# Expert weights loaded in halves, with the further blocks' loads and gathers placed ahead

## The diff under test

Gate and up weights of each block are loaded as two halves over the contraction (k of 0 to 3, and 4 to 7), in the order gate 0, up 0, gate 1, up 1, down. TensorE waits for each half by itself and signals each half as used (`gu0`, `gu1`). The further blocks signal on the same semaphores as the regular ones: the load for further block j waits for block 30 (j = 0) or for further block j-1. Their rows are transposed one block ahead, between the gate and up matmuls and the transposes of the hidden values; the rows behind the last further block, which nobody uses, are transposed as well.

```diff
-            def expert_load(l, e_expr, u, before=None, y_before=None, y="y"):
+            def expert_load(l, e_expr, u, before=None, y_before=None):
...
-                if before is not None:
-                    sp.wait_ge(sem(f"gu_{l}"), before)
-                sp.dma_start(parts[0], gate_rows[:, row, :, :]).then_inc(sem(f"wgu_{l}_{u}"), 16)
-                sp.dma_start(parts[1], up_rows[:, row, :, :]).then_inc(sem(f"wgu_{l}_{u}"), 16)
+                for g in range(2):
+                    if before is not None:
+                        sp.wait_ge(sem(f"gu{g}_{l}"), before)
+                    sp.dma_start(parts[0][:, :, g:g + 1, :], gate_rows[:, row, g:g + 1, :]).then_inc(sem(f"wgu{g}_{l}_{u}"), 16)
+                    sp.dma_start(parts[1][:, :, g:g + 1, :], up_rows[:, row, g:g + 1, :]).then_inc(sem(f"wgu{g}_{l}_{u}"), 16)
...
-                sp.wait_ge(sem(f"gu_{l}"), EXPERTS - 1)
-                sp.wait_ge(sem(f"y_{l}"), EXPERTS - 1)
-                sp.sem_inc(sem(f"ov_y_{l}"), GRANT)
                 with sp.If(n_ov > 0), sp.Fori(0, n_ov) as j:
                     e = sp.value_load(route[0:1, bass.ds(j + 1, 1)], min_val=0, max_val=EXPERTS - 1)
-                    sp.wait_ge(sem(f"ov_hid_tr_{l}"), j + GRANT)
-                    expert_load(l, e, 0, None, j + GRANT, "ov_y")
+                    used = j + (j + OVERFLOW) // (OVERFLOW + 1) + EXPERTS - 1
+                    expert_load(l, e, 0, used, used)
...
             def gate_up(...):
-                pe.wait_ge(sem(f"wgu_{l}_{u}"), nth * 32 + 32)
                 for k in range(KD):
+                    if k % 4 == 0:
+                        pe.wait_ge(sem(f"wgu{k // 4}_{l}_{u}"), nth * 32 + 32)
                     for h in range(2):
...
-                ins.then_inc(sem(f"gu_{l}"), 1)
+                    if k % 4 == 3:
+                        ins.then_inc(sem(f"gu{k // 4}_{l}"), 1)
...
                 down(l, 1, last // 2, last)
+                x_transposes(l, 0, EXPERTS // 2, EXPERTS)
                 pe.wait_ge(sem("route_dve"), 4 * l + ROUTED)
                 n_ov = pe.value_load(route[0:1, 0:1], min_val=0, max_val=OVERFLOW)
-                pe.sem_inc(sem(f"ov_hid_tr_{l}"), GRANT)
                 with pe.If(n_ov > 0), pe.Fori(0, n_ov) as j:
-                    x_transposes(l, 0, j + EXPERTS // 2, j + EXPERTS)
                     gate_up(l, 0, j + EXPERTS // 2, j + EXPERTS)
-                    hid_transposes(l, j + EXPERTS, "ov_hid_tr")
-                    down(l, 0, j + EXPERTS // 2, j + EXPERTS, "ov_y")
+
+                    x_transposes(l, 0, j + EXPERTS // 2 + 1, j + EXPERTS + 1)
+                    hid_transposes(l, j + EXPERTS)
+                    down(l, 0, j + EXPERTS // 2, j + EXPERTS)
```

More of the change, by code:

```diff
@@ L328, in expert_load @@
                          for lo in (0, UP, DOWN)]
-                if before is not None:
-                    sp.wait_ge(sem(f"gu_{l}"), before)
-                sp.dma_start(parts[0], gate_rows[:, row, :, :]).then_inc(sem(f"wgu_{l}_{u}"), 16)
-                sp.dma_start(parts[1], up_rows[:, row, :, :]).then_inc(sem(f"wgu_{l}_{u}"), 16)
+                for g in range(2):
[3 more added lines that the diff above has]
+                    sp.dma_start(parts[1][:, :, g:g + 1, :], up_rows[:, row, g:g + 1, :]).then_inc(sem(f"wgu{g}_{l}_{u}"), 16)
                 if y_before is not None:
-                    sp.wait_ge(sem(f"{y}_{l}"), y_before)
+                    sp.wait_ge(sem(f"y_{l}"), y_before)
                 sp.dma_start(parts[2], down_rows[:, row, :, :]).then_inc(sem(f"wd_{l}_{u}"), 16)
@@ L378, in moe_loads @@
                     sp.dma_start(area[:, M_QK:AREA].rearrange("p (k n) -> p k n", k=KD), mlstm_rows[:, :, 0:qk]).then_inc(sem("w_qk"), 16)
-                sp.wait_ge(sem(f"y_{l}"), EXPERTS)
-                sp.wait_ge(sem(f"ov_y_{l}"), n_ov + GRANT)
+                sp.wait_ge(sem(f"xb_used_{l}"), EXPERTS + 1)
+                sp.wait_ge(sem(f"y_{l}"), n_ov + EXPERTS)
                 sp.wait_ge(sem("z_whole"), l + 1)
@@ L780, in x_transposes, with gate_up, hid_transposes @@
                 ins.then_inc(sem(f"xb_used_{l}"), 1)
-            def gate_up(l, u, nth, b, x=None):
+            def gate_up(l, u, nth, b):
                 pe.wait_ge(sem(f"xbT_{l}"), b + 1)
                 pe.wait_ge(sem(f"hid_{l}"), b)
-                pe.wait_ge(sem(f"wgu_{l}_{u}"), nth * 32 + 32)
                 for k in range(KD):
+                    if k % 4 == 0:
+                        pe.wait_ge(sem(f"wgu{k // 4}_{l}_{u}"), nth * 32 + 32)
                     for h in range(2):
                         ins = pe.matmul(ps[64 * h:64 * h + 64, 0, :].rearrange("p (m n) -> p m n", m=2),
-                                        xbT[u if x is None else x][:, k % 4, k // 4, :],
+                                        xbT[u][:, k % 4, k // 4, :],
                                         w_gu(u)[:, :, k, h * 256:(h + 1) * 256], start=(k == 0), stop=(k == KD - 1))
-                ins.then_inc(sem(f"gu_{l}"), 1)
-            def hid_transposes(l, b, done="hid_tr"):
+                    if k % 4 == 3:
+                        ins.then_inc(sem(f"gu{k // 4}_{l}"), 1)
+            def hid_transposes(l, b):
                 pe.wait_ge(sem(f"hid_{l}"), b + 1)
@@ L800, in hid_transposes, with down @@
                     ins = pe.transpose(ps[:, 6, r * P:(r + 1) * P], units[:, r, :], ident)
-                ins.then_inc(sem(f"{done}_{l}"), 1)
-            def down(l, u, nth, b, done="y"):
+                ins.then_inc(sem(f"hid_tr_{l}"), 1)
+            def down(l, u, nth, b):
                 pe.wait_ge(sem(f"wd_{l}_{u}"), nth * 16 + 16)
@@ L812, in down @@
                                         w_dn(u)[:, k, half * 512:(half + 1) * 512], start=(k == 0), stop=(k == 3))
-                ins.then_inc(sem(f"{done}_{l}"), 1)
+                ins.then_inc(sem(f"y_{l}"), 1)
             def moe(l):
@@ L1170, in sigmoid, with take_hid @@
                 def sigmoid(b):
-                    act.wait_ge(sem(f"gu_{l}"), b + 1)
+                    act.wait_ge(sem(f"gu1_{l}"), b + 1)
                     act.activation(sig, ps[:, 0, 0:256], ACT.Sigmoid).then_inc(sem(f"sig_{l}"), 1)
-                def take_hid(b, done="hid_tr", nth=None):
-                    act.wait_ge(sem(f"{done}_{l}"), b + 1 if nth is None else nth)
+                def take_hid(b):
+                    act.wait_ge(sem(f"hid_tr_{l}"), b + 1)
                     act.activation(hidT, ps[:, 6, 0:256].rearrange("p (r h s) -> p r h s", r=2, h=2), ACT.Copy)\
@@ L1200, in moe @@
                 step(EXPERTS - 1, 1, last=True)
+                take_x(EXPERTS, 0)
                 act.wait_ge(sem("route_dve"), 4 * l + ROUTED)
@@ L1203, in moe @@
                 with act.If(n_ov > 0), act.Fori(0, n_ov) as j:
-                    take_x(j + EXPERTS, 0)
                     sigmoid(j + EXPERTS)
-                    take_hid(j + EXPERTS, "ov_hid_tr", j + 1 + GRANT)
+                    take_x(j + EXPERTS + 1, 0)
+                    take_hid(j + EXPERTS)
             def mlstm_take(job):
@@ L1668, in moe, with hidden @@
             def moe(l):
-                def hidden(b, done="hid_tr", nth=None):
+                def hidden(b):
                     dve.wait_ge(sem(f"sig_{l}"), b + 1)
-                    dve.wait_ge(sem(f"{done}_{l}"), b if nth is None else nth)
+                    dve.wait_ge(sem(f"hid_tr_{l}"), b)
                     dve.tensor_tensor(hid, sig, ps[:, 0, 0:256], ALU.mult).then_inc(sem(f"silu_{l}"), 1)
@@ L1675, in hidden, with take_y @@
                     dve.tensor_tensor(hid, hid, ps[:, 0, 256:512], ALU.mult).then_inc(sem(f"hid_{l}"), 1)
-                def take_y(b, u, nth, done="y", y=None):
-                    dve.wait_ge(sem(f"{done}_{l}"), b + 1 if y is None else y)
+                def take_y(b, u, nth):
+                    dve.wait_ge(sem(f"y_{l}"), b + 1)
                     if nth is not None:
@@ L1700, in moe @@
                 with dve.If(n_ov > 0), dve.Fori(0, n_ov) as j:
-                    hidden(j + EXPERTS, "ov_hid_tr", j + GRANT)
-                    dve.wait_ge(sem(f"z_stored_{l}_0"), j * 16 + 16 * (EXPERTS // 2))
-                    take_y(j + EXPERTS, 0, None, "ov_y", j + 1 + GRANT)
+                    hidden(j + EXPERTS)
+                    take_y(j + EXPERTS, 0, j + EXPERTS // 2)
             def mlstm_gates():
```

## The program it belongs to

```python
affinity = sigmoid(xf @ router_w)                 # 512 tokens, 32 experts in 4 groups
group = argmax(sum of the 2 best in each group)   # then the 2 best experts in that group
weight = aff / aff.sum(-1)                        # of the two chosen
hid = silu(xb @ w_gate[e]) * (xb @ w_up[e])       # w_gate, w_up: 1024 x 512
out = (hid @ w_down[e]) * weight                  # w_down: 512 x 1024
x = x + g_f * (out of the first choice + out of the second)
```

## The kernel as it stood

| | |
|---|---|
| median of 3 runs | 2007.36 us (2002.59 to 2011.32) |
| profiled execution | 2005.52 us, span 2003.4 us |
| TensorE busy | 1572.5 us (78%) |
| gate and up matmuls (L790) | 552.2 us in 2144 records, that is 67 blocks |
| idle before them, ended by the load of `w_up` | 229.4 us |
| down matmuls (L811) | 241.6 us |
| loaded in all | 536.99 MB read from HBM |

### One profiled run, no edit

How to read it: one execution, slowest core, us unless ns; L and a number is a source line. 1 busy time by engine, 2 the same in 40 slices (tenths; PEclk the granted TensorE clock), 3 DMA queues, 4 the chain that set the end, 5 groups by cost and what they waited for, 6 DMA issues and landing times.

```text
span 2003.4 us, 18453 instructions
## 1 busy us (share of the span) xinstructions
PE 1572.5 (78%) x6631; PEld 714.6 (36%) x6631; DVE 620.0 (31%) x1201; ACT 346.2 (17%) x862; POOL 229.5 (11%) x305
## 2 busy tenths in 40 slices
PE   1797799997777878788763999989587787887782
PEld 0444556654322222222221454454432222222220
DVE  5675579876100000001004344052410000010012
ACT  0213268721101000000001011140110000000000
POOL 1100000001211111111112000100211111111110
PEclk9998669997889988888886899999598988999897
DMA  9642300057699999999968532140489999999986
GB/s 334 225 163 84 116 1 2 1 168 283 239 399 395 414 408 394 411 406 409 416 255 317 198 127 99 50 156 9 177 345 406 406 400 404 413 414 408 403 330 249
DMA packets 124228, 542.67 MB, mean 271 GB/s; under 512 B 20410, under 2 KB 57563, under 8 KB 72724
## 3 DMA queue, kind: packets, MB, share of 16 engines
q1 hardware_dynamic: 113300, 525.22, 66.3%
q0 software_dynamic: 10880, 16.82, 2.3%
HBM read 536.99 MB, written 23.86 MB: 280 GB/s over the span
## 4 chain that ended last, share of the span: by engine, by line
PE 54%; DMA 34%; DVE 6%; SPq 2%; issue 1%; ACT 1%; POOL 1%; PEldq 0%; DVEq 0%; PEld 0%; POOLq 0%; ACTq 0%
DMA area<-in_moe_w_up 31%; PE ps L790 15%; PE ps L811 6%; PE ps L882 6%; PE ps L750 6%; PE ps L623 5%; PE ps L865 3%; PE ps L708 3%; PE ps L721 2%; PE ps L737 2%; DMA ada_bias<-in_ada_b 1%; DVE hn L1375 1%; PE ps L611 1%; DVE ada_acc L1330 1%; PE ps L934 1%
## 5 line engine op out<-in xcount | busy, mean ns | idle before, releaser
L790 PE MATMUL ps<-area,hT 128*64 128x512 f32 x2144 | 552.2, 674 | 229.4 <-DMA area<-in_moe_w_up 229.4
L790 PEld LDWEIGHTS ps<-area,hT 128*64 128x64 f32 x2144 | 166.3, 155 | 569.1 <-issue 333.5
L1673 DVE TENSOR_TENSOR hT<-hT,ps 128x256 f32<-128x256 f32 x67 | 28.2, 421 | 839.8 <-ACT hT L1172 839.8
L811 PE MATMUL ps<-area,hT 128*64 128x512 f32 x1072 | 241.6, 592 | 2.6 <-issue 1.6
L1172 ACT ACTIVATE hT<-ps 128x256 f32<-128x256 f32 x67 | 25.7, 383 | 742.4 <-PE ps L790 742.4
L811 PEld LDWEIGHTS ps<-area,hT 128*64 128x64 f32 x1072 | 77.4, 137 | 152.8 <-issue 152.8
L882 PE MATMUL ps<-area,hT 128*128 128x512 f32 x256 | 113.4, 599 | 0.0
L750 PE MATMUL ps<-area,hT 128*128 128x512 f32 x256 | 110.4, 593 | 1.2 <-ACT hT L1260 0.8
L623 PE MATMUL ps<-area,hT 128*128 128x512 f32 (+1 forms) x256 | 104.9, 567 | 3.2 <-ACT hn L1063 2.2
L513 POOL COPY row_cur<-slot_row 128x1 int32 (+1 forms) x67 | 13.0, 194 | 809.2 <-DVE hn L1682 809.2
L1682 DVE TENSOR_TENSOR hn<-ps,arena 128x512 f32<-128x512 f32 x67 | 46.3, 691 | 155.1 <-PE ps L811 155.1
(11 more groups left out here) (271 smaller groups left out, 1571.4 us busy)
## 6 DMA issues: line engine op xcount, KB each, us to landing
area<-in_moe_w_gate SPq DMA_DIRECT2D x67, 2048.0 KB, 14.4
area<-in_moe_w_up SPq DMA_DIRECT2D x67, 2048.0 KB, 18.9
area<-in_moe_w_down SPq DMA_DIRECT2D x67, 2048.0 KB, 10.7
ada_buf<-in_ada_w SPq DMA_DIRECT2D x21, 1536.0 KB
arena<-in_ada_w SPq DMA_DIRECT2D x11, 1536.0 KB
area<-in_mlstm_w_in SPq DMA_DIRECT2D x3, 4096.0 KB, 14.4
area<-in_nsa_w_in SPq DMA_DIRECT2D x8, 920.0 KB, 14.8
area<-in_nsa_cmp_w SPq DMA_DIRECT2D x2, 2048.0 KB, 11.9
```

The source lines that it names most:

```text
L790: ins = pe.matmul(ps[64 * h:64 * h + 64, 0, :].rearrange("p (m n) -> p m n", m=2), xbT[u if x is None else x][:, k % 4, k // 4, :], w_gu(u ...
L811: ins = pe.matmul(ps[64 * half:64 * half + 64, 4, :], hidT[:, k % 2, k // 2, :], w_dn(u)[:, k, half * 512:(half + 1) * 512], start=(k == 0 ...
```

## Measured

New time over old: 0.9739, so faster.

The changed kernel takes 1954.24 us (median of 4 runs, 1949.67 to 1956.98) against 2005.36 us before: ratio 0.9739, 95% interval 0.9713 to 0.9764, that is 47 to 58 us less. The 2005.36 us are the median of 4 runs, one more than in the table of the time before.

A forecast was written before the change was run, and what follows sets the result against it. Weight loads were taken to bound the regular blocks, and loads in series with the work the ends of the layers. Regular blocks 8, layer 0's end 17, layer 1's end 10: 2007.4 - 8 - 17 - 10 = 1972 us, range 1956 to 1988 us.

The forecast's parts named there:

- The ends of the layers: Further blocks: loads in series with work; issuing them earlier saves about 17 us in layer 0, 10 us in layer 1.
- The transposes of rows that nobody uses: Further blocks: the unused rows' gather stands ahead of the hidden transposes, so layer 0's second wait goes only partly, some 6 us.
- regular blocks at 3 us: Regular blocks: earlier loads join a hardly ever empty queue, so only 0.3% of roughly 950 us, about 3 us.
- 3 us for the first block of each layer: First block of each layer: TensorE works while little is queued, so earlier loads save some 3 us.
- a half that is *used* earlier: Regular blocks: using a half earlier lets the next load be issued earlier; about 8 us together with each layer's first block.
- The way to a slower kernel: Regular blocks: two TensorE stops per block prolong the low clock, 1 us more each, 2040 us; slower by over 0.5%: 0.03.

## Afterwards

### Why the prediction was right in direction and at the ends of the layers, and wrong in the regular blocks

- **The outcome.** Forecast were 1972 us (1956 to 1988) and faster at 0.93; measured were 1954.24 us against 2005.36 us, ratio 0.9739 (0.9713 to 0.9764). The direction was right. The time lies just below the range, and the gain of 51 us is larger than the 35 us that were summed.
- **The main cause** is earlier requests for weights, in two places: 28 us at the ends of the layers, where the load of a further block no longer waits for TensorE's last regular block, and 20 us in the 64 regular blocks, where the DMA queue ran dry behind the latest of these requests. Before, the next load was asked for 12.2 us (median) behind the arrival of a block's gate and up weights, and with the change 7.1 us; what the DMA engines lost between 580 and 980 us fell from 14.9 to 6.0 us.
- **The ends of the layers: right.** I had put layer 0 at 17 us and layer 1 at 10 us; they came to 17.5 us (49.1 to 31.6) and 10.8 us (25.7 to 14.9). The 10 us of idle before the first further block's matmuls became 0.88 us, and they ran in 7.09 us and not in 8.5. The transposes of rows that nobody uses, which wait for their gather, held TensorE up as forecast, for 2.16 us in layer 0, but only for 0.33 us in layer 1, where the sum left some 2 us for it. With the new order at the ends alone, weights whole, the kernel took 1982.27 us (ratio 0.9899), and the ends came to 52.7 us of both layers; the halves took off the last 6 us.
- **The step that failed: regular blocks at 3 us.** I read two DMA queues that were 95.0% and 4.7% busy, with one slice below nine tenths, as having 0.3% to give. The measured gain in the regular blocks is 20 us of 1012. A busy share near one did not mean full: it counts the time that packets take, and stretches at full rate show 1.01 to 1.02. The rate in the same view told it: 407 GB/s in the mean, where its full slices have 420 and more, is 3 to 4% of some 950 us, about 30 to 35 us to be had at most. Between 750 and 775 us the rate fell to 26 GB/s, beside a request that came 12.8 us behind the arrival of the weights.
- **The second wrong term: 3 us for the first block of each layer**, 6 us in all, from loads asked for some 3 us sooner there. (3 and 6 make 9 us, and I had written about 8 for all regular blocks.) With the release at the second half alone those loads go out 8.7 us behind the first gate matmul in layer 0 and not 5.5, and yet the regular blocks took 992.4 us against 992.3. One profiled execution of each can't show less than a microsecond or two, but not 6 us.
- **Which part of the loading by halves did it.** I had written that a half that is *used* earlier lets the next load go out earlier. Halves do two things, start TensorE earlier and release their place earlier, and only one counts. With the early release taken away the kernel took 1957.74 us (0.9771, interval 0.9738 to 0.9803, which overlaps the changed kernel's), with the early start taken away 1976.59 us (0.9868). SyncE issues in order and stands at the down load, so what frees it is the end of the down matmuls, and the early start moves that by some 3.5 to 5 us: only 16 gate and up matmuls are left behind the last byte, and these mostly run at the full clock.
- **Early work or early request?** With loads in the changed kernel asked for 4.3 us later and TensorE left alone, the kernel took 1968.29 us (0.9822), at the same granted clock of 0.94. With whole loads and no early start, but the down matmuls ahead of the gate and up matmuls, it took 1956.06 us (0.9757). Both say request; the second brings back all of the regular blocks' gain (992.8 us). The first gave back only half of it, 9.8 us, which alone would leave room for another share of the early start; the swap, which has no early start, leaves none that is needed.
- **Late means some 12 us here, and it comes with the low clock.** In the kernel before, blocks whose next request came 10.6 us behind the arrival of their weights lost no DMA time, and those at 12.6 to 13.5 us lost 1.4 us each. The first had run their 32 gate and up matmuls in 7.1 us after 1.9 us of idle, the others in 9.6 us after 5.2 us. Of 52 blocks, the changed kernel with later requests has only 7 behind 12 us, and they make some 6 of the 8 us by which its DMA engines lost more there than in the changed kernel: most of its requests were later, but not late enough to cost much. I had named the low clock as a risk of the change, and not as a cost of the kernel before. How much of the 20 us is the clock's alone was not tested.
- **The way to a slower kernel** that I named, TensorE at the low clock for longer because it stops twice per block, did not come: the granted clock between 580 and 980 us rose from 0.89 to 0.94.
- **A part of the distance in the traces is chance.** The profiled execution of the changed kernel, 1949.67 us, was its fastest; it reached the first gate matmul 6.1 us sooner than before, and the profiled executions of eight kernels, alike up to there but for the weight loads, vary there by 8.6 us.

### What to carry to other kernels

Where loads bound a kernel with two places, look at the time from the arrival of the last weights to the next request, and compare it with what is still queued: here up to 15 us of loads were queued, a request at 10.6 us lost nothing and one at 13 us lost 1.4 us. Look at the latest requests and not only at the median, and at TensorE's clock in their blocks. Read the rate of the stretch against that of its best slices, and not the busy share. Find the wait at which the issuing engine really stands, as only what moves that wait helps; swapping two groups of matmuls did here in the regular blocks what halves and new semaphores did, with one line.

### What the runs showed of the hardware

- **Transfers end raggedly.** The queue before was emptying from 762 us on, and the up weights were taken at 766.23: for some 4 us the rate was between 26 and 249 GB/s, while the load was not complete. The Trainium skill, in DMA: Bandwidth & Descriptors, section "Why a DMA increments its semaphore by 16 and not by 1", says that a transfer runs on up to 16 engines that finish independently and that the semaphore counts them. This trace agrees: it shows the share falling step by step (6, 2, 0, 0 tenths) ahead of the landing, and of 761.8 to 765.8 us its DMA view has 16 packets under 512 B (4 bytes each), 15 of them by 763.8 us and the last behind 765.4 us:

```profile
DMA packets 77, 0.50 MB, mean 125 GB/s; under 512 B 16, under 2 KB 16, under 8 KB 16
```

  Read by that section, they are the 16 engines' counts, and the last engine was done some 3.9 us behind the first. An engine that is done early can only go on with the next load if it was asked for by then, which would be why 12 to 13 us can be too late though the loads queued then, up to 6.3 MB, take 15 us at 420 GB/s. No run tested this step by itself.
- **The same 32 router matmuls of layer 0 took 3.66 or 6.87 us.** In the changed kernel the granted clock was 1.00 between 468 and 480 us (2.4 GHz). In the kernel before it was 0.66 in the mean between 470 and 488 us, as it fell to the lower level, 1.2 GHz, at 475.6 us, and in the changed kernel only at 480.1 us. TensorE had just stood idle for about 2 us in both (1.81 and 2.18 us), and the program there is the same:

```profile
480.14 6.87 PE L611 MATMUL ps<-arena,hT 128*128 128x32 f32 x32
```

```profile
476.27 3.66 PE L611 MATMUL ps<-arena,hT 128*128 128x32 f32 x32
```

  The first row is of the kernel before, the second of the changed one. Six of the eight profiled executions have 6.87 us. These matmuls alone make 3.2 us of chance, which a comparison of two traces should not put down to the change.
